# A decoder step on one Trainium2 core: cached keys and values read two tokens to a partition, past bias made in that order

## The edit

A page now fills 64 of the 128 partitions, every second one, with two consecutive tokens (4 KB) in each; the other partitions hold the page that lies two places further in the list, so two transfers fill two slots. The list of pages is stored so that these two pages are eight apart in the sequence. A transposed slot then holds every second token of two pages. The first transpose of a pair waits for both transfers, and so does the first value product. The past bias is made in that order: the triangular table gets permuted columns, each of its matmuls is split into two of 64 output partitions, and each copy of ScalarE into two that write every second column; its DRAM tensor has rows of 256 instead of 128. The number of page transfers (512) and their bytes stay as they are.

```diff
@@ -109,7 +109,7 @@
         "q_dec": q_dec, "q_dec_s": q_dec_s, "k_dec": k_dec, "k_dec_s": k_dec_s,
         "dmask": dmask, "dmask_s": dmask_s, "causal": causal, "seq_rows": seq, "seq_cols": cols,
         "new_mask": new_mask, "swap": swap, "comb": comb,
-        "after": (i[:, None] > i[None, :]),
+        "after": (i[:, None] > (2 * (i % (P // 2)) + i // (P // 2))[None, :]),
         "upto": (same & (e >= 0)),
     }
     return {n: np.ascontiguousarray(a, dtype=f) for n, a in tables.items()}
@@ -2577,6 +2577,21 @@
                                                       min_val=0, max_val=g.io["cache_fox_k"].shape[0] - 1)[1]
 
 
+def page_rows(buf, slot, y):
+
+    return buf[y::2, slot:slot + 2, :].rearrange("p s c -> p (s c)")
+
+
+def two_tokens(page):
+
+    return page.rearrange("(i s) h d -> i (s h d)", s=2)
+
+
+def pairs_of(half):
+
+    return [(4 * half + 2 * par, 4 * half + 2 * y + par, y) for par in range(2) for y in range(2)]
+
+
 def first_keys(g):
     return g.br[:, 0:4, :].rearrange("p a t -> p (a t)")[:, 0:2 * QUAD * 512].rearrange("p (s c) -> p s c", s=2 * QUAD)
 
@@ -2595,7 +2610,7 @@
         lft = [x.rearrange("p (b g h) -> p b g h", b=NSEQ // 2, g=NPG) for x in rows]
         late, size = mix[:, 4:KD, :].rearrange("p j t -> p (j t)"), NSEQ * (NPG + 1) * H_F
         tot = [late[:, s * size:(s + 1) * size].rearrange("p (b g h) -> p b g h", b=NSEQ, g=NPG + 1) for s in range(2)]
-        out = late[:, 0:2 * NSEQ * P].rearrange("p (c t) -> p c t", c=2 * NSEQ)
+        out = late[0:DK, 0:4 * NSEQ * P].rearrange("p (c t) -> p c t", c=2 * NSEQ)
         after, upto = g.sb(ctx, "d_after", [P, P]), g.sb(ctx, "d_upto", [TS, TS])
         lfx = g.sb(ctx, "d_lfx", [TS, 2, 2, 4, LSEQ])
 
@@ -2641,9 +2656,11 @@
                                      allow_slow_non_contiguous=True).then_inc(indexed, 16)
                     elif (j, i) == (0, 1):
                         for e in range(2):
-                            half = g.pages[:].rearrange("o (b n e) -> o b n e", b=NSEQ, e=2)[:, :, :, e]
-                            sp.dma_start(half, io["page_table"][:, e * (NPG // 2):(e + 1) * (NPG // 2)].unsqueeze(0),
-                                         allow_slow_non_contiguous=True).then_inc(listed, 16)
+                            for y in range(2):
+                                at = e * HG + y * (HG // 2)
+                                part = g.pages[:].rearrange("o (b u y e) -> o b u y e", b=NSEQ, y=2, e=2)[:, :, :, y, e]
+                                sp.dma_start(part, io["page_table"][:, at:at + HG // 2].unsqueeze(0),
+                                             allow_slow_non_contiguous=True).then_inc(listed, 16)
                         for name, dst in (("after", after), ("upto", upto), ("new_mask", bias_n)):
                             sp.dma_start(dst[:], io[name]).then_inc(const, 16)
                     elif (j, i) == (EARLY - 1, 0):
@@ -2654,12 +2671,13 @@
 
                 over_tiles(sp, load, special)
                 sp.wait_ge(stored, 32 * NSEQ)
-                sp.wait_ge(listed, 32)
+                sp.wait_ge(listed, 64)
                 sp.wait_ge(branch, 2 * KD + 1)
                 first = pages_of(g, 0)
-                for s in range(2 * QUAD):
-                    src = io["cache_fox_k"][first[s]].rearrange("t h d -> t (h d)")
-                    sp.dma_start(first_keys(g)[:, s, :], src).then_inc(g.k_ok[s], 16)
+                for half in range(2):
+                    for slot, n, y in pairs_of(half):
+                        sp.dma_start(page_rows(first_keys(g), slot, y), two_tokens(io["cache_fox_k"][first[n]]))\
+                            .then_inc(g.k_ok[n], 16)
 
             @block.gpsimd
             def _(pool):
@@ -2722,8 +2740,9 @@
                         e, x = divmod(c, 2)
                         own = lft[e // 4][:, e % 4, x * HG:(x + 1) * HG, :].rearrange("p g h -> p (g h)")
                         behind = tot[1][:, e, x * HG + 1:(x + 1) * HG + 1, :].rearrange("p g h -> p (g h)")
-                        nc.tensor.matmul(work[:, c % NSEQ, :], own, after[:], start=True, stop=False)
-                        mm = nc.tensor.matmul(work[:, c % NSEQ, :], behind, g.ones[:], start=False, stop=True)
+                        for y in HALVES:
+                            nc.tensor.matmul(work[y, c % NSEQ, :], own[:, y], after[:], start=True, stop=False)
+                            mm = nc.tensor.matmul(work[y, c % NSEQ, :], behind[:, y], g.ones[:], start=False, stop=True)
                     mm.then_inc(summed, 1)
 
                 def special(j, i):
@@ -2758,7 +2777,9 @@
                     elif (j, i) in ((2, 1), (3, 0)):
                         x = j - 2
                         act.wait_ge(summed, x + 1)
-                        nc.scalar.copy(out[:, x * NSEQ:(x + 1) * NSEQ, :], work[:]).then_inc(read, 1)
+                        for y, rows_y in enumerate(HALVES):
+                            ins = nc.scalar.copy(out[:, x * NSEQ:(x + 1) * NSEQ, y::2], work[rows_y])
+                        ins.then_inc(read, 1)
 
                 over_tiles(act, part, special)
 
@@ -2903,17 +2924,18 @@
                 with sp.Fori(0, CHUNKS - 1) as c:
                     ahead, now = pages(c + 1), pages(c)
                     for half in range(2):
-                        for s in range(half * QUAD, (half + 1) * QUAD):
-                            sp.wait_ge(k_turned, c * CH + (s + 1))
-                            sp.dma_start(k_in[:, s, :], keys[ahead[s]].rearrange("t h d -> t (h d)")).then_inc(k_ok[s], 16)
+                        for slot, n, y in pairs_of(half):
+                            if y == 0:
+                                sp.wait_ge(k_turned, c * CH + (slot + 2))
+                            sp.dma_start(page_rows(k_in, slot, y), two_tokens(keys[ahead[n]])).then_inc(k_ok[n], 16)
                         sp.wait_ge(valued, c * 8 + (4 * half + 4))
-                        for s in range(half * QUAD, (half + 1) * QUAD):
-                            sp.dma_start(v_in[:, s, :], values[now[s]].rearrange("t h d -> t (h d)")).then_inc(v_ok[s], 16)
+                        for slot, n, y in pairs_of(half):
+                            sp.dma_start(page_rows(v_in, slot, y), two_tokens(values[now[n]])).then_inc(v_ok[n], 16)
                 final = pages(CHUNKS - 1)
                 for half in range(2):
                     sp.wait_ge(valued, 8 * (CHUNKS - 1) + 4 * half + 4)
-                    for s in range(half * QUAD, (half + 1) * QUAD):
-                        sp.dma_start(v_in[:, s, :], values[final[s]].rearrange("t h d -> t (h d)")).then_inc(v_ok[s], 16)
+                    for slot, n, y in pairs_of(half):
+                        sp.dma_start(page_rows(v_in, slot, y), two_tokens(values[final[n]])).then_inc(v_ok[n], 16)
                 sp.wait_ge(k_turned, NSEQ * NPG)
                 sp.dma_start(w_last, io["w_fox_o"].rearrange("(k p) c -> p k c", p=P)).then_inc(last_ok, 16)
                 for s in range(2):
@@ -2927,7 +2949,7 @@
                         pool.wait_ge(pturned, step_of((half - 2) * QUAD + QUAD - 1) + 1)
                     for pp, par in SETS:
                         row = ROWS * (2 * pp + par)
-                        src = bias_past[2 * b + par, 4 * pp:4 * pp + 4, 2 * QUAD * x:2 * QUAD * (x + 1)]\
+                        src = bias_past[2 * b + par, 4 * pp:4 * pp + 4, QUAD * x:QUAD * (x + 1)]\
                             .rearrange("i g t -> i (g t)").unsqueeze(1).broadcast_to([4, LSEQ, 2 * QUAD * PAGE])
                         pool.dma_start(ring[x][row:row + ROWS].rearrange("r m k t -> r (m k t)"), src).then_inc(biased[x], 16)
 
@@ -2976,7 +2998,9 @@
                 def turn(u, i):
                     n = u * QUAD + i
                     s = n % CH
-                    pe.wait_ge(k_ok[s], 16 * (n // CH + 1))
+                    if i % 2 == 0:
+                        for y in range(2):
+                            pe.wait_ge(k_ok[u % 2 * QUAD + 2 * y + i // 2], 16 * (n // CH + 1))
                     if n >= 2:
                         pe.wait_ge(kt_ok, n - 1)
                     for c in range(PAIRS):
@@ -3022,8 +3046,10 @@
                     for y in range(2 if v else 1):
                         for x, (pp, par) in enumerate(SETS):
                             if v:
-                                n = u * QUAD + 2 * y + par
-                                pe.wait_ge(v_ok[n % CH], 16 * (n // CH + 1))
+                                n = u * QUAD + 2 * par + y
+                                if y == 0:
+                                    for page in range(2):
+                                        pe.wait_ge(v_ok[u % 2 * QUAD + 2 * page + par], 16 * (n // CH + 1))
                             values = v_in[:, n % CH, pp * 2 * P:(pp + 1) * 2 * P] if v else g.v_s[0:TS, pp * 2 * P:(pp + 1) * 2 * P]
```

(4 more changed lines are left out.)

## What the kernel has to compute

```python
past_k = cache_fox_k[page_table].reshape(db, past_len, H_F, D_F)
past_v = cache_fox_v[page_table].reshape(db, past_len, H_F, D_F)
past_lf = cache_fox_logf[page_table].reshape(db, past_len, H_F)
...
c_all = lax.cumsum(lf_all, axis=1)
...
s = jnp.einsum('bqhd,bkhd->bhqk', qi, k) * scale
s = s + ci.transpose(0, 2, 1)[..., None] - ckT
p = jax.nn.softmax(s, axis=-1)
return jnp.einsum('bhqk,bkhd->bqhd', p.astype(v.dtype), v)
```

## Baseline

| what | value |
|---|---|
| median of three runs | 3413.34 us |
| span of the profiled execution, first to last instruction | 3400.7 us |
| TensorE busy, share of the span | 3116.0 us, 92% |
| weight loads of TensorE, share of the span | 2824.1 us, 83% |
| VectorE, ScalarE, GpSimd busy | 36%, 29%, 27% |
| 2100 to 2200 us (sample attention): TensorE busy, DMA share, rate | 94.04 us of 100, 0.93, 301 GB/s |
| 1860 to 1930 us (before it): TensorE busy, DMA share, rate | 64.98 us of 70, 0.14, 45 GB/s |
| median time from issue to landing, a page of keys / of values | 5.8 us / 6.6 us |

### Its profile

How to read it: one execution, slowest core, us unless ns; L and a number is a source line. 1 busy time by engine, 2 the same in 40 slices (tenths; PEclk the granted TensorE clock), 3 DMA queues, 4 the chain that set the end, 5 groups by cost and what they waited for, 6 DMA issues and landing times. The chain is left out here.

```text
span 3400.7 us, 60108 instructions
## 1 busy us (share of the span) xinstructions
PE 3116.0 (92%) x22058; PEld 2824.1 (83%) x22058; DVE 1240.9 (36%) x2305; ACT 975.8 (29%) x1945; POOL 928.3 (27%) x825
## 2 busy tenths in 40 slices
PE   7999998997898998688999999999895999998997
PEld 6999998996896998556888766666695999998997
DVE  6433333324307332554111122223345433333335
ACT  5333332001101111354100144444335333332002
POOL 0444442333220221022111112112072444442331
PEclk8999999998898999999999999999897999999998
DMA  6222224211112212311111399999542222214212
GB/s 224 77 76 76 76 83 146 96 57 37 28 28 61 56 38 66 100 50 42 38 50 47 109 303 306 300 303 299 194 118 96 77 76 76 76 63 172 96 58 80
DMA packets 312588, 369.95 MB, mean 109 GB/s; under 512 B 24608, under 2 KB 209388, under 8 KB 311156
## 3 DMA queue, kind: packets, MB, share of 16 engines
q1 hardware_dynamic: 301012, 352.12, 32.0%
q0 software_dynamic: 11424, 15.76, 1.7%
HBM read 321.58 MB, written 46.20 MB: 108 GB/s over the span
## 5 line engine op out<-in xcount | busy, mean ns | idle before, releaser
L801 PE MATMUL u_b<-xc_hi_f,u_w_hi 128*128 128x272 f32 x2464 | 717.7, 291 | 35.4 <-DVE br L900 15.1
L801 PE MATMUL u_b<-xc_hi_f,u_w_lo 128*128 128x272 f32 x2464 | 715.8, 290 | 0.0
L801 PE MATMUL u_b<-xc_lo_f,u_w_hi 128*128 128x272 f32 x2464 | 712.1, 289 | 0.0
L801 PEld LDWEIGHTS u_b<-xc_hi_f,u_w_hi 128*128 128x128 f32 x2464 | 466.6, 189 | 36.9 <-issue 36.9
L801 PEld LDWEIGHTS u_b<-xc_lo_f,u_w_hi 128*128 128x128 f32 x2464 | 467.4, 190 | 0.0
L801 PEld LDWEIGHTS u_b<-xc_hi_f,u_w_lo 128*128 128x128 f32 x2464 | 466.3, 189 | 0.0
L770 POOL TENSOR_TENSOR u_w_lo<-br,u_w_hi 128x512 fp32r<-128x512 f32 x231 | 298.4, 1316 | 336.4 <-ACT u_w_hi L822 336.4
L900 DVE TENSOR_TENSOR br<-br,u_b 128x272 f32<-128x272 f32 x440 | 184.5, 436 | 552.2 <-PE u_b L801 545.3
L834 ACT COPY br<-u_b 128x272 f32<-128x272 f32 x352 | 126.5, 386 | 424.4 <-PE u_b L801 423.2
L1082 DVE SCALAR_TENSOR_TENSOR br<-f_acc,br 128x1092 f32 x80 | 103.6, 1295 | 323.7 <-PE f_acc L214 323.7
L2983 PEld LDWEIGHTS d_ktp<-ident_sb,br 128*128 128x128 f32 x1024 | 116.0, 143 | 77.5 <-DMA br<-cache_fox_k 36.0
(11 more groups left out here) (444 smaller groups left out, 6324.0 us busy)
## 6 DMA issues: line engine op xcount, KB each, us to landing
br<-cache_fox_k SPq DMA_DIRECT2D x256, 256.0 KB, 5.8
br<-cache_fox_v SPq DMA_DIRECT2D x256, 256.0 KB, 6.6
hid_d<-br SPq DMA_DIRECT2D x44, 544.0 KB, 3.2
mem<-w_ffn_down SPq DMA_DIRECT2D x80, 256.0 KB, 2.9
mem<-w_out SPq DMA_DIRECT2D x24, 512.0 KB, 4.1
mem<-w_ffn_gate SPq DMA_DIRECT2D x11, 1024.0 KB, 5.7
br<-w_ffn_up SPq DMA_DIRECT2D x11, 1024.0 KB, 5.4
br<-w_ffn_gate SPq DMA_DIRECT2D x11, 1024.0 KB, 5.6
```

The source lines that it names most:

```text
L801: mm = nc.tensor.matmul(dst, wt[:, q, k, :], src[:, q, k, :], start=(k == 0 and x == 0 and q not in (3, 6)), stop=(k == H - 1 and x == 2), ...
```

## Measured

The edit cost 1.5% of the run time.

The changed kernel takes 3458.31 us, the median of four runs (3455.17 to 3459.79), beside 3412.94 us for the kernel before in its runs up to then. The ratio is 1.0146, with a 95% interval from 1.0133 to 1.0159: 45 us or 1.5% slower. The profiled execution took 3455.17 us, that of the kernel before 3403.30 us, the lowest of its four runs; so the two spans, 3453.2 us and 3400.7 us, lie 52.5 us apart, a little more than the medians.

What follows compares the result with a forecast made beforehand. The prediction took TensorE as the nearer limit of the sample attention, with the DMA engines next. About 16 us less waiting for pages and 5 us of added work gave -11 us, 3402 us, range 3389 to 3414 us.

Steps and rivals of the forecast that it cites:

- What bounds the stage: Sample attention, some 485 us: TensorE the nearer limit, busy 94 us of 100, DMA share 0.93; late pages cost 24.5 us.
- What the change adds: Added work: 4 us of past sums on TensorE, about 1 us for ScalarE's split copies and waiting for two pages; +5 us.
- Faster transfers: Page loads in sample attention: packets 10 to 15% cheaper per byte, 14 to 18 us of TensorE's 24.5 us waits go.
- The DMA share: DMA engines in the sample attention: their share was to fall from 0.93 to about 0.83.
- One reading behind the size: Load of w_fox_o with 4 KB pieces, read as running at up to 416 GB/s; 2 KB loads reached 340 to 397.
- Past sums: TensorE, past bias: 32 to 64 matmuls, 7.5 us at full cost, taken as 4 us because alternating halves overlap partly.
- The way to the other side: Page waits stay or grow some 5 us, past sums pay 7.5 us: about 3425 us; slower by over 0.2%: chance 0.10.

## Review

### Why the prediction was wrong

It said -11 us, 3402 us, and gave a slower kernel a chance of 0.10; measured were +45 us, 3458 us. The cause is the time that SyncE needs to issue the page transfers. A transfer of 64 rows of 4 KB takes SyncE 475 ns, one of 128 rows of 2 KB takes 333 ns. SyncE issues 16 of them in a round and then works for 6.1 us on the list of pages, almost without waiting for anybody; its round grew from 15.5 to 17.1 us on average. Its loads of keys stretched from 470.5 to 520.0 us, and the stage with them. With nothing but two semaphore increments put on SyncE behind each transfer of the kernel before, about 1.5 us a round, the kernel took 3452.68 us, 1.38% more, where the change costs 1.46%. With SyncE's loop unrolled and the list read half as often, the changed kernel took 3381.09 us, 0.67% less than the kernel before.

**What bounds the stage: wrong, and this is the step that failed.** The prediction took TensorE, busy 94 us of 100, as the nearer limit and the DMA share of 0.93 as the next; of TensorE's 24.5 us of waits for late pages it said that this "is about all that faster transfers can return". Neither share was the limit, and the issuing engine had no place in the sum. With the loop of SyncE unrolled and its list read half as often, the kernel before took 3366.28 us, 40 us less, and the score matmuls of the sample attention took 448.3 us (1936.3 to 2384.6) instead of 488.7 us. A busy share near 1 of an engine that is fed just in time does not say that this engine sets the pace. The view of SyncE's own waits, which shows 1.1 us in the loop's two issue lines before the change, points to who does; the two edits of its loop show it.

**What the change adds: the dear term was left out.** The prediction did not speak of issuing and so took it to cost the same for any shape. The trace of before already had 64 rows and 128 rows side by side, in stores of 4 KB a row at one line: eight of 128 rows took a median of 333 ns each, one of 64 rows 534 ns.

```profile
L1140 SPq DMA_DIRECT2D y_prompt<-br x8: 332/333/348, 3365.0 to 3393.5; - x8
L1140 SPq DMA_DIRECT2D y_sample<-br x1: 534/534/534, 3396.1 to 3396.1; - x1
```

**Faster transfers: right in kind, well under half the size.** A byte was said to cost 10 to 15% less. The packets moved it 6% quicker than before, but with the old layout and time taken from SyncE they were 2.5% quicker already (341 GB/s instead of 333 with all 16 engines busy), so some 3.5% is left for the larger pieces (353 GB/s). The DMA share fell to about 0.81, where 0.83 was said; that agreement is luck, since the same bytes in a stage of 539 instead of 489 us would by themselves bring 0.93 to 0.84. No gain of it showed in the time. One reading behind the size was slightly off too: the row with the 4 KB pieces of a weight load has one slice of 433 GB/s, above the 416 GB/s that were read as its peak.

**Past sums: 4 us foreseen, none measured.** The bias of the past tokens takes twice as many matmuls, each half as wide, and the prediction took half of their full cost. The first half took 3.73 us before and 3.77 us after (1720.45 to 1724.22), with 32 matmuls instead of 16. The timeline of the change shows why, two halves of 64 columns starting in the time of one:

```profile
1722.69 0.44 PE L2744 MATMUL d_work<-d_after,mem 128*64 128x128 f32 x4
1722.90 0.44 PE L2745 MATMUL d_work<-ones_sb,mix 128*64 128x128 f32 x4
1723.12 0.44 PE L2744 MATMUL d_work<-d_after,mem 128*64 128x128 f32 x4
```

Four matrix passes of 128 columns start every 0.22 us, the time that two of full width took before. The trace of before could have said so: its value products on tiles of 32 columns took 1.05 us for 16 passes of 256 columns, 0.26 ns a column, where the full-width past sums took 0.87 ns; that is under a third, not the half that the prediction read.

**The way to the other side: the wrong reason.** As the strongest way to a slower kernel the prediction named waiting for the later page of a pair, and pieces on alternate partitions that gain no rate, and gave 3425 us. With the paired waits alone the kernel before took 3407.28 us, ratio 0.9998 (0.9987 to 1.0010), and the alternate partitions did gain a little rate. The change was slower than that figure, by a way that was not on the list.

**What stays open.** With the loop unrolled and the list read half as often in both, the old layout took 3366.28 us and the new one 3381.09 us. Whether these 15 us come from the dearer issue, from the paired waits or from something else was not tested.

### What to carry to other kernels

Where many transfers go out of one queue, add up the issuing engine's round: issues, register work, list reads, loop branch. If the engine's own waits in that loop are near zero, it is the first suspect, whatever the busy shares of the others; a run that gives it time, or takes some, tells. And a change to the shape of a transfer must first be priced by the duration of its issue. A shorter time from issue to landing does not say that transfers got quicker: it also comes with later issuing. Here an unrolled loop that reads the page list once a round instead of twice was worth 40 us in the kernel before.

### What the runs showed of the hardware that was not expected

- The duration of an issue went with the shape and not with the bytes: loads of 256 KB and stores of 512 KB as 128 rows both took 333 ns, loads of 256 KB as 64 rows 475 ns on alternate and 468 ns on neighbouring partitions.
- 64 rows on neighbouring partitions were written at 230 GB/s with the DMA engines full, 225 ns a packet; on alternate partitions a packet of the same size took 147 ns. The Trainium skill (SBUF — State Buffer, Door 1: The DMA port swizzle) has the partitions 0 to 63 on one half of the 16 ports and 64 to 127 on the other, so that a page on every second partition reaches all of them; the two packet times agree with that, though no run here counts the ports.
- Semaphore increments on SyncE are not free: two of them, on a semaphore without a reader, behind each of 16 transfers brought its fastest round from 15.0 to 16.6 us, that of the changed kernel; four issues in a row went from 2.08 to 2.45 us with six increments between them, 0.06 us each.
